# Two weight remainders per mixer formed by GpSimd instead of VectorE

### What is the reference?

```python
def hybrid_mixer(h, positions, w_in, pe_k, w1_k, w2_k, pe_v, w1_v, w2_v,
                 w_conv, attn_out_norm, conv_out_norm, w_out):
    z = h @ w_in
    ...
    attn = nsa_group(q, kc, vc, ks, vs, kw, vw, gates, positions, pe_k, w1_k, w2_k, pe_v, w1_v, w2_v)
    conv = short_conv_group(bg, cg, xc, w_conv)
    merged = jnp.concatenate([rms_norm(attn, attn_out_norm), rms_norm(conv, conv_out_norm)], axis=-1)
    return merged @ w_out
```

### Which lines change?

The halves of the conv output's part of `w_out` are noted while the stream is planned; GpSimd forms their remainders between `pool_rstd` of the conv output and `pool_rstd_of` of the attention tiles, and VectorE's loop leaves them out. What is computed, the buffers and ScalarE's casts stay.

```diff
+        self.u_halves = []
...
+        self.on_pool = {*self.by_pool, *(h for halves in self.u_halves for h in halves)}
...
                 self.used[u_part.c] = u_part.c + 2.5
+                self.u_halves.append([half.h for half in u_part.halves])
...
     def dve_split(self, n=1):
...
-        while self.dve_half in self.by_pool:
+        while self.dve_half in self.on_pool:
             self.dve_half += 1
...
     def pe_wait_half(self, half):
-        self.nc.tensor.wait_ge(*self.s.at("half_lo_pool" if half.h in self.by_pool else "half_lo", half.h))
+        self.nc.tensor.wait_ge(*self.s.at("half_lo_pool" if half.h in self.on_pool else "half_lo", half.h))
...
         self.pool_conv(st)
         self.pool_rstd((st, "u"), 6)
+        for h in self.u_halves[self.layer]:
+            self.pool_split(h)
         self.pool_rstd_of((st, "o"), 4, 1)
         self.pool_rstd_of((st, "o"), 4, 0)
...
             if i >= 2:
                 self.dve_mod_turn(i - 2)
-            if i in (5, 6):
-                self.dve_split(1)
```

### Where does the old version spend its time?

How to read it: one execution, slowest core, us unless ns; L and a number is a source line. 1 busy time by engine, 2 the same in 40 slices (tenths; PEclk the granted TensorE clock), 3 DMA queues, 4 the chain that set the end, 5 groups by cost and what they waited for, 6 DMA issues and landing times.

```text
span 2505.7 us, 31968 instructions
## 1 busy us (share of the span) xinstructions
PE 2447.7 (98%) x13068; PEld 1668.3 (67%) x13068; DVE 1099.6 (44%) x1700; ACT 904.9 (36%) x1446; POOL 171.6 (7%) x162
## 2 busy tenths in 40 slices
PE   7999999999999999999999999999999999999998
PEld 6888778888888688897977888444444444444433
DVE  5446574554555755568766655321111111111111
ACT  5435464444445454466655642211111111101111
POOL 1000200000002000050700000000000000000000
PEclk9999999999999999999999999999999999999999
DMA  6546665555556765433432347999999999999997
GB/s 255 185 169 223 247 233 188 183 195 191 183 194 226 262 227 185 156 135 118 169 103 100 125 136 257 415 432 430 431 430 430 432 431 431 431 430 431 431 431 328
DMA packets 72789, 688.34 MB, mean 275 GB/s; under 512 B 8322, under 2 KB 8466, under 8 KB 12272
## 3 DMA queue, kind: packets, MB, share of 16 engines
q1 hardware_dynamic: 69680, 675.98, 68.9%
q0 software_dynamic: 3008, 10.95, 1.3%
HBM read 683.76 MB, written 1.05 MB: 273 GB/s over the span
## 4 chain that ended last, share of the span: by engine, by line
PE 81%; DMA 9%; DVE 5%; ACT 4%; issue 2%; POOL 0%; SPq 0%; ACTq 0%; DVEq 0%
PE bank L446 39%; PE bank L3017 21%; DMA work<-in_stream 4%; DMA ring<-in_stream 4%; PE bank L2964 4%; PE bank L1920 4%; PE bank L3006 2%; PE bank L484 2%; ACT split_r L401 1%; DVE work L1978 1%; DVE ring_r L412 1%; PE bank L765 1%; PE bank L2320 1%; PE bank L1302 1%; PE bank L487 1%
## 5 line engine op out<-in xcount | busy, mean ns | idle before, releaser
L412 DVE TENSOR_TENSOR ring_r<-ring,split_r 128x2048 fp32r<-128x2048 f32 (+1 forms) x211 | 474.8, 2274 | 347.2 <-ACT split_r L401 347.0
L446 PE MATMUL bank<-split_r,xT_r 128*128 128x512 f32 (+1 forms) x1760 | 546.5, 388 | 2.3 <-ACT work L1426 1.3
L401 ACT CAST split_r<-ring 128x2048 fp32r<-128x2048 f32 (+1 forms) x228 | 429.1, 1904 | 159.3 <-PE bank L446 123.6
L446 PEld LDWEIGHTS bank<-split_r,xT_r 128*128 128x128 f32 x1760 | 328.9, 188 | 70.9 <-issue 3.4
L446 PE MATMUL bank<-ring_r,xT_r 128*128 128x512 f32 (+1 forms) x880 | 339.5, 386 | 0.0
L446 PE MATMUL bank<-split_r,work_r 128*128 128x512 f32 x960 | 300.9, 391 | 0.5 <-DVE ring_r L412 0.5
L3017 PE MATMUL bank<-ring,work 128*64 128x512 f32 x1152 | 258.1, 596 | 4.0 <-DMA ring<-in_stream 2.3
L446 PEld LDWEIGHTS bank<-split_r,work_r 128*128 128x128 f32 x960 | 180.3, 188 | 38.0 <-DVE ring_r L412 0.9
L446 PE MATMUL bank<-ring_r,work_r 128*128 128x512 f32 x480 | 186.8, 389 | 0.0
L446 PEld LDWEIGHTS bank<-ring_r,xT_r 128*128 128x128 f32 x880 | 165.5, 188 | 31.9
L3017 PEld LDWEIGHTS bank<-ring,work 128*64 128x64 f32 x1152 | 78.9, 137 | 152.5 <-issue 145.3
(11 more groups left out here) (409 smaller groups left out, 3064.4 us busy)
## 6 DMA issues: line engine op xcount, KB each, us to landing
ring<-in_stream SPq DMA_DIRECT2D x256, 1024.0 KB, 5.0
ring<-in_stream SPq DMA_DIRECT2D x72, 2048.0 KB, 26.0
split<-in_stream SPq DMA_DIRECT2D x48, 2048.0 KB, 26.8
xT<-in_stream SPq DMA_DIRECT2D x24, 2048.0 KB, 26.3
work<-in_stream SPq DMA_DIRECT2D x24, 2048.0 KB, 27.2
x<-in_stream SPq DMA_DIRECT2D x24, 1024.0 KB, 25.1
work<-in_stream SPq DMA_DIRECT2D x24, 1024.0 KB, 27.3
row<-in_rows POOLq DMA_DIRECT2D x6, 512.0 KB, 4.5
```

The source lines that it names most:

```text
L401: act.copy(hi, self.part(half, self.ring)).then_inc(*up("half_hi", half.h))
L412: dve.tensor_tensor(self.part(half, self.ring_lo), self.part(half, self.ring), hi.bitcast(F32), ALU.subtract).then_inc(*up("half_lo", half.h))
L446: mm = self.nc.tensor.matmul(out, a[x][a_at], w[y][w_at], start=start and n == 0, stop=stop and n == 2)
```

### What were the times without the change?

| quantity | before |
|---|---|
| median of 3 runs | 2505.52 us (2504.1 to 2505.56) |
| profiled execution | 2506.98 us, span 2505.7 us |
| PE (TensorE) busy | 2447.7 us, 98% |
| DVE (VectorE) busy | 1099.6 us, 44% |
| ACT (ScalarE) busy | 904.9 us, 36% |
| POOL (GpSimd) busy | 171.6 us, 7% |
| chain that ended last | PE 81%, DMA 9%, DVE 5%, ACT 4%, issue 2%, POOL 0% |

### What was predicted before the run?

TensorE was taken to bound the mixer; 0.3 to 0.4 us gained a mixer, 0.6 to 0.8 us for two, gave 2504.8 us, with 8 chances in 10 for 2502.8 to 2506.6.

### What happened to the run time?

The edit cost 0.76% of the run time.

The kernel became slower: 2525.39 us (median of 6 runs, 2522.65 to 2528.89) against 2505.54 us before (median of 6 runs), a ratio of 1.0076 with a 95% interval of 1.0066 to 1.0085.

What follows compares the result with a forecast made beforehand.

Steps and rivals of the forecast that it cites:

- VectorE costs time only where TensorE waits for it: In the mixer's turns 5 to 7, TensorE is busy almost without a break; VectorE's time counts only where TensorE waits.
- At most 0.4 us a mixer comes free: Ahead of the value product at 318.99 us, TensorE's 0.43 us wait was to shrink, freeing at most about 0.4 us.
- The forecast gain of 0.6 to 0.8 us for both mixers: 0.3 to 0.4 us a mixer, the second mixer taken to be like the first.
- GpSimd's remainders are in time: GpSimd's subtractions were to end near 319.5 and 324.3 us, ahead of their uses at 324.94 and near 330.
- GpSimd and VectorE slow each other a little, 1.5 us a mixer at worst: Strongest way to slower: mutual slowing in 9 us of each mixer, about 1.5 us lost each, 2508.5 us; called unlikely.
- the slack behind the conv part: TensorE's conv part of the output product, begun at 324.94 us, runs on some 5 us, making a loss unlikely.
- a late reciprocal root of the attention norm: Attention tile 1's root, expected near 325.2 instead of 321.2 us, used at 325.99; if late, VectorE's following remainders slip.
- The range and the 3% for slower: Whole kernel: 2502.8 to 2506.6 us with 8 chances in 10; slower by over 0.2% had a chance of 0.03.

### Why was the prediction wrong?

The main cause: while GpSimd forms a remainder, a VectorE operation with two inputs in SBUF stands still until GpSimd's instruction ends. In each mixer two such operations, on 8 numbers per partition and 0.17 us long elsewhere, fell beside GpSimd's two subtractions of 4.5 us and took 4.28 and 3.92 us; they lie between TensorE's turn (transposition) of one modulation chunk and its product for the next, so TensorE waited 7.70 us. With these two operations given one input from PSUM, and GpSimd's subtractions left as they were, the kernel took 2506.93 us against 2505.91 before (ratio 1.0001, interval 0.9991 to 1.0010), where the change itself took 2525.39 us.

Point by point:

- *VectorE costs time only where TensorE waits for it.* This was right, and is why the holds cost so much: it is TensorE that waits.
- *At most 0.4 us a mixer comes free.* The forecast gain of 0.6 to 0.8 us for both mixers was too small for these runs to show. In the trace with one PSUM input, TensorE's wait of 0.43 us ahead of the value product had gone, but a wait of 0.38 us for the bias sum had come, with the gate product on the PSUM bank at 0.70 us instead of 0.17; the interval of the ratio leaves 2.3 to 2.5 us either way.
- *GpSimd's remainders are in time.* Right: in the changed kernel the second was done at 322.77 us, 9.6 us ahead of the conv part's first matmul, and with one PSUM input, where TensorE no longer stood still, still 0.85 us ahead. Lateness was not the cause: with VectorE forming all remainders, and GpSimd doing work of that size whose result nobody used, the kernel still rose to 2514.18 us.
- *GpSimd and VectorE slow each other a little, 1.5 us a mixer at worst, and the slack behind the conv part makes that unlikely.* This is the step that failed. The loss was to come from a late reciprocal root of the attention norm; that root was done at 323.71 us and first used at 333.08. The mechanism was looked for in the wrong form and place: not a slowing spread over the work of both engines, which would be next to nothing for an operation on 8 numbers, but a hold for the rest of GpSimd's instruction; and not in the remainders behind the conv part, where there is slack, but in two operations that release TensorE. The sum had this term at nothing and its price at worst at 1.5 us a mixer; it measured 8.75 us with the change in the first mixer alone: holds of 4.11 and 3.74 us, and TensorE's next product in 3.57 us instead of 1.92 behind the wait (granted clock 0.52 of 2.4 GHz from 324.1 to 327.5 us, so nearly all of it at 1.2 GHz), less a wait of 0.43 us that went, which add up to 9.1. The trace of the kernel before could have shown it: in a later stage two subtractions of VectorE on 1,024 columns took 2.81 and 2.65 us beside GpSimd's, more than the 2.28 us of those on 2,048, and both ended 1.1 us after GpSimd's did.
- *The range and the 3% for slower* followed from that step. Of the 18.7 us between the traces of before and after, 14.3 lie in the two mixers. Another 3.8 came at the start of the expert loop, where TensorE ran at half clock for some 10 us; in a second trace of the same program it didn't, and the span was 16.8 us over that of before, 14.9 of it in the mixers. What brings the lower clock there in one execution and not in another, the runs don't settle, nor why the medians of the changed kernel lay 19.9 us above the kernel before in one set of runs and 14.4 in another.

The Trainium skill's page "SBUF — State Buffer", section "Who interferes with whom", says that a VectorE instruction with two SBUF inputs contends with a GpSimd instruction that reads SBUF, and, of VectorE's two-port modes, that whichever issues first keeps the shared port pair for the whole instruction while the other blocks fully. This case's traces agree with the first, and show such a full block for a plain `tensor_tensor` of two SBUF inputs: 4.28 us for 0.17, ending 0.03 us after GpSimd. No trace here tells in which mode a VectorE instruction ran. The page also says that with at most one SBUF input, outside two-port modes, there is no contention; the run with one PSUM input agrees (0.17 us in the midst of GpSimd's 4.56).

### What carries over to other kernels?

Before work is moved to GpSimd, list VectorE's operations with two SBUF inputs that can fall beside it, look in the trace for one-input ones that are held too (the product of a 128x4 tile with a constant took 0.49 and 0.81 us beside taps of the convolution instead of 0.17), and price each by the rest of GpSimd's instruction, not by its own length; a tiny operation that releases the bounding engine is the worst place. Two remedies were measured here: an input from PSUM removed the hold entirely (ratio 1.0001), and GpSimd instructions of a quarter of the length cut the loss from 20 us to about 3 (ratio 1.0012, interval 1.0002 to 1.0021). An operation that is short everywhere but has a maximum near another engine's duration is the sign to look for in a trace; it shows as busy time, not as a wait.

### What was not expected of the hardware?

- In these traces the hold goes by who starts first. With GpSimd working beside a VectorE that formed its own remainders, a VectorE subtraction that began 0.23 us earlier kept its 2.29 us, and GpSimd's instruction took 5.51 us where the same one took 3.60 when it began first.
- The hold ends with one instruction even where GpSimd has more queued: with subtractions of 512 columns back to back, VectorE was held 0.87 and 0.19 us, not for the 9.9 us in which GpSimd was busy.
- TensorE's product after its 7.7 us wait ran for most of its length at the lower clock (1.2 GHz; granted 0.50 of 2.4 GHz from 320 to 325 us) and took 3.30 to 3.57 us instead of 1.92, so the wait cost some 1.4 to 1.65 us more than its own length.
